# Two-layer hybrid trunk: mixer steps reordered, long scores kept in PSUM up to exp, one remainder of W_out on GpSimd

## The edit

The semaphore `a_max` now counts one for a short step and two for a long one (`score_max`). In a long step VectorE adds the mask in place in PSUM and takes the maximum from there in two reductions, one per bank; ScalarE's exp reads PSUM and writes SBUF. Before, VectorE copied or masked all of it into SBUF first. The order of the steps is changed on all three engines: the first scores come right behind the convolution and ahead of the compressed keys; pool, group 1 and convolution results are taken before the compressed scores; the long scores come ahead of the compressed scores; the compressed output moves into the attention steps. The remainder of `wout[1]` moves from VectorE to GpSimd, and that of `wout[2]` to the end of VectorE's mixer.

```diff
--- before.py
+++ after.py
@@ -322,6 +322,9 @@
         MOE = WOUT[1] + W_OUT_UNITS
         MOE2 = MOE + NE * FFN_UNITS
         HEAD = lay["band"][0]
+
+        def score_max(L, i):
+            return 6 * L + (1, 3, 4, 6)[i]
         LAY_LOADED = 16 * 12
@@ -531,6 +534,10 @@
                 for t in range(NT):
                     nc.gpsimd.tensor_tensor(rs[:, t, 0:7], ss[:, t, 0:7], C("mhalf")[:, 0:7], ALU.pow).then_inc(qk_rstd, 1)
                 rsqrt(rsc[:], ssc[:], HD, kc_ss, L + 1, kc_rstd)
+                u = Unit(WOUT[L] + 1)
+                pool.wait_ge(s_hi, u.n + 1)
+                pool.wait_ge(s_lo, u.n)
+                nc.gpsimd.tensor_tensor(u.lo[:, :], u.raw[:, :], u.hi[:, :].bitcast(F32), ALU.subtract).then_inc(s_lo, 1)
                 for t in range(NT):
                     rsqrt(rsy[:, t, 1:4], ssy[:, t, 1:4], GW, y_sq, 8 * L + 6, y_rstd)
                 for t in range(NT):
@@ -654,28 +661,15 @@
                 round_unit(act, wout[2])
                 def probs(i):
-                    act.wait_ge(a_max, 4 * L + i + 1)
+                    act.wait_ge(a_max, score_max(L, i))
+                    if i % 2 and 4 * L + i >= 2:
+                        act.wait_ge(a_T, 6 * L + (3 if i == 3 else 0))
                     for h in range(NH):
-                        n = P * (i % 2 + 1)
-                        nc.scalar.activation(sc[:, i % 2, h, 0:n], sc[:, i % 2, h, 0:n], ACT.Exp,
-                                             bias=mx[:, i, h:h + 1], accum_out=sm[:, i, h:h + 1]).then_inc(a_exp, 1)
-
-
-                act.wait_ge(cs_in, L + 1)
-                nc.scalar.activation(scc[:], scc[:], ACT.Exp).then_inc(cs_exp, 1)
-                probs(0)
-
-                act.wait_ge(mix_done, 6 * (L + 1))
-
-                def square_y(t, m):
-                    nc.scalar.activation(junk[:, :], xn[:, t, m * GW:(m + 1) * GW], ACT.Square,
-                                         accum_out=ssy[:, t, m:m + 1]).then_inc(y_sq, 1)
-
-                for n in range(6):
-                    square_y(n // 3, n % 3 + 1)
-                    act.wait_ge(y_sq, 8 * L + n + 1)
-                act.wait_ge(cT_psum, L + 1)
-                nc.scalar.copy(pcT[:].rearrange("p t q -> p (t q)"), bank[7][:, 0:NT * P]).then_inc(cT_ready, 1)
+                        if i % 2:
+                            o, s = sc[:, 1, h, :], bank[2 + h % 2][:, h // 2 * S:(h // 2 + 1) * S]
+                        else:
+                            o = s = sc[:, 0, h, 0:P]
+                        nc.scalar.activation(o, s, ACT.Exp, bias=mx[:, i, h:h + 1], accum_out=sm[:, i, h:h + 1]).then_inc(a_exp, 1)
                 def copy_probs(i):
@@ -686,13 +680,28 @@
                             act.wait_ge(a_o, k)
                         nc.scalar.copy(pT[:, kt], bank[4 + kt][:, :].rearrange("p (h q) -> p h q", h=NH)).then_inc(a_Tr, 1)
+                def square_y(t, m):
+                    nc.scalar.activation(junk[:, :], xn[:, t, m * GW:(m + 1) * GW], ACT.Square,
+                                         accum_out=ssy[:, t, m:m + 1]).then_inc(y_sq, 1)
+
+                probs(0)
+                copy_probs(0)
+                act.wait_ge(mix_done, 6 * L + 2)
+                for n, (m, t) in enumerate([(3, 0), (3, 1), (2, 0), (2, 1), (1, 0), (1, 1)]):
+                    if m == 1:
+                        act.wait_ge(mix_done, 6 * (L + 1))
+                    square_y(t, m)
+                    act.wait_ge(y_sq, 8 * L + n + 1)
+                act.wait_ge(cs_in, L + 1)
+                nc.scalar.activation(scc[:], scc[:], ACT.Exp).then_inc(cs_exp, 1)
+                probs(1)
+                act.wait_ge(cT_psum, L + 1)
+                nc.scalar.copy(pcT[:].rearrange("p t q -> p (t q)"), bank[7][:, 0:NT * P]).then_inc(cT_ready, 1)
+                copy_probs(1)
                 k = 3 * L + 1
-                copy_probs(0)
-                for i in (1, 2):
+                for i in (2, 3):
                     probs(i)
                     copy_probs(i)
-                probs(3)
-                copy_probs(3)
                 split_hi(k, k, Y_ORDER[0:6])
                 for t in range(NT):
@@ -884,20 +893,20 @@
                     t = i % 2
                     dve.wait_ge(a_s, 4 * L + i + 1)
+                    mask = bc(C("causal"), 1, 2)
+                    if t:
+                        src = [bank[2 + e][:, :].rearrange("p (m k) -> p m k", m=2) for e in range(2)]
+                        settle(*[tt(s[:, :, P:S], s[:, :, P:S], mask, ALU.add) for s in src])
+                        for e in range(2):
+                            V.tensor_reduce(mx[:, i].rearrange("p (m e) -> p e m", e=2)[:, e], src[e], AX_X, ALU.max,
+                                            negate=True).then_inc(a_max, 1)
+                        return
                     if 4 * L + i >= 2:
-                        dve.wait_ge(a_T, 6 * (L if i >= 2 else L - 1) + [4, 6, 1, 3][i])
-                    b0 = 2 * (i % 2)
-                    n = P * (t + 1)
-                    done = []
-                    for e in range(2):
-                        src = bank[b0 + e][:, 0:2 * n].rearrange("p (m k) -> p m k", m=2)
-                        dst = sc[:, t].rearrange("p (m e) k -> p e m k", e=2)[:, e]
-                        if t:
-                            done.append(V.tensor_copy(dst[:, :, 0:P], src[:, :, 0:P]))
-                        done.append(tt(dst[:, :, n - P:n], src[:, :, n - P:n], bc(C("causal"), 1, 2), ALU.add))
-                    settle(*done)
-                    V.tensor_reduce(mx[:, i, :], sc[:, i % 2, :, 0:P * (t + 1)], AX_X, ALU.max, negate=True).then_inc(a_max, 1)
+                        dve.wait_ge(a_T, 6 * L + (1 if i else -2))
+                    settle(*[tt(sc[:, 0].rearrange("p (m e) k -> p e m k", e=2)[:, e, :, 0:P],
+                                bank[e][:, 0:S].rearrange("p (m k) -> p m k", m=2), mask, ALU.add) for e in range(2)])
+                    V.tensor_reduce(mx[:, i, :], sc[:, 0, :, 0:P], AX_X, ALU.max, negate=True).then_inc(a_max, 1)
                 dve.wait_ge(pr_ready, 10 * L + 4)
@@ -962,35 +971,39 @@
                 for j in range(2):
                     tt(hidp[:, j, :, 0:NCMP], bc(hx[:, j], 1, NH), bc(hz[:, j], 1, NH), ALU.mult).then_inc(hid_ready, 1)
                 rest_unit(dve, wout[0])
+                scores(0)
                 dve.wait_ge(kcvc_psum, L + 1)
                 link(V.tensor_copy(kcs[:, 0, :], bank[4][0:CP, 128:192]))
                 link(tt(kcs[:, 1, :], kcs[:, 0, :], kcs[:, 0, :], ALU.mult))
                 V.tensor_reduce(ssc[:], kcs[:, 1, :], AX_X, ALU.add).then_inc(kc_ss, 1)
                 tt(vbd[:], bc(bank[4][:, 192:256], 1, NH), bc(C("blk"), 2, HD), ALU.mult).then_inc(vbd_ready, 1)
+                dve.wait_ge(conv_psum, L + 1)
+                tt(xn[:, :, 3 * GW:4 * GW], bank[3][:, :].rearrange("p (t d) -> p t d", t=NT), pr[:, :, BG:BG + GW],
+                   ALU.mult).then_inc(mix_done, 1)
                 dve.wait_ge(kc_rstd, L + 1)
                 link(V.scalar_tensor_tensor(kcs[:, 2, :], kcs[:, 0, :], rsc[:, 0:1], gkc[0:CP, :], ALU.mult, ALU.mult))
                 for i in rope(kcs[:, 2, :], C("ccos", CP), C("csin", CP), [krp[:, i, :] for i in range(4)]):
                     i.then_inc(kc_ready, 1)
-                rest_unit(dve, wout[1])
+                dve.wait_ge(poolY_psum, L + 1)
+                tt(xn[:, :, 2 * GW:3 * GW], bank[2][:, :].rearrange("p (t d) -> p t d", t=NT), bc(psc[:, :], 1, NT),
+                   ALU.mult).then_inc(mix_done, 1)
                 dve.wait_ge(kcT_psum, L + 1)
                 for e in range(2):
                     V.tensor_copy(kcT[e * HD:(e + 1) * HD, e, :], bank[4][0:HD, 256:256 + CP]).then_inc(kcT_ready, 1)
-
-                dve.wait_ge(conv_psum, L + 1)
-                tt(xn[:, :, 3 * GW:4 * GW], bank[3][:, :].rearrange("p (t d) -> p t d", t=NT), pr[:, :, BG:BG + GW],
-                   ALU.mult).then_inc(mix_done, 1)
+                dve.wait_ge(sgu_psum, L + 1)
+                for g in range(NH):
+                    V.scalar_tensor_tensor(xn[:, :, GW + g * HD:GW + (g + 1) * HD],
+                                           bank[5][:, :].rearrange("p (t d) -> p t d", t=NT)[:, :, g * HD:(g + 1) * HD],
+                                           cols[:, SGB_ROW + L * NH + g:SGB_ROW + L * NH + g + 1], pr[:, :, U0 + g * HD:U0 + (g + 1) * HD], ALU.add,
+                                           ALU.mult).then_inc(mix_done, 1)
                 dve.wait_ge(cs_psum, L + 1)
-                for t in range(NT):
-                    i = tt(scc[:, t], bank[6][:, t * P:(t + 1) * P].rearrange("p (h n) -> p h n", h=NH),
-                           bc(C("cmask")[:, t * CP:(t + 1) * CP], 1, NH), ALU.add)
-                    count[0] += 1
-                    i.then_inc(dve_order, 1)
-                dve.wait_ge(dve_order, count[0])
```

(145 more changed lines are left out.)

## What the kernel has to compute

```python
for layer in range(2):
    hn = rms_norm(x, attn_norm_g[layer])
    proj = hn @ w_in                      # 1024 x 2188: q, kc, vc, ks, vs, kw, vw, gates, u, v, pool, conv
    # group 0: attention, 4 heads of 64, gated sum of three branches
    #   o_c: softmax(q . compressed keys) @ compressed values    (15 blocks)
    #   o_s: softmax(q . k_sel, causal) @ v_sel                  (256 keys: every block is selected)
    #   o_w: softmax(q . k_win, causal) @ v_win                  (window 512 > 256 keys)
    # group 1: u * (w_s @ rms_norm(v) + b_s)    group 2: pooled differences @ pool_w * scale
    # group 3: bg * short causal convolution of cg * hin
    y = concat([rms_norm(g) for g in groups])         # per group of 256 columns
    x = x + y @ w_out
    x = x + (swiglu(rms_norm(x)) if layer == 0 else top-2-of-8 expert swiglu(rms_norm(x)))
```

## Baseline

| | |
|---|---|
| median of 3 runs | 1468.49 us (1468.01 to 1471.29) |
| profiled execution | 1468.15 us, span 1466.3 us |
| TensorE (PE) busy | 1429.5 us, 97% |
| VectorE (DVE) busy | 1145.1 us, 78% |
| ScalarE (ACT) busy | 945.1 us, 64% |
| GpSimd (POOL) busy | 57.3 us, 4% |
| chain that ended last | PE 93%, DVE 3%, DMA 2%, ACT 1% |
| `wlo` by VectorE, L356 | 404 times, mean 2286 ns |

### Profiler output for the unedited kernel

How to read it: one execution, slowest core, us unless ns; L and a number is a source line. 1 busy time by engine, 2 the same in 40 slices (tenths; PEclk the granted TensorE clock), 3 DMA queues, 4 the chain that set the end, 5 groups by cost and what they waited for, 6 DMA issues and landing times.

```text
span 1466.3 us, 19152 instructions
## 1 busy us (share of the span) xinstructions
PE 1429.5 (97%) x6836; PEld 1186.4 (81%) x6836; DVE 1145.1 (78%) x949; ACT 945.1 (64%) x834; POOL 57.3 (4%) x81
## 2 busy tenths in 40 slices
PE   7979999999989999999999999999999999999998
PEld 5868888888877888888888888888888888888886
DVE  4585555555577698888988889889888888888887
ACT  5355434344445577777777777777777777777774
POOL 3002000000010000000000000000000000000000
PEclk9989999999999999999999999999999999999999
DMA  9728555554531499999999999999999999999994
GB/s 362 221 86 234 179 196 182 189 193 152 189 114 58 168 365 382 372 386 377 376 329 379 371 365 407 370 325 389 377 368 387 379 372 321 390 376 356 412 397 152
DMA packets 194939, 440.07 MB, mean 300 GB/s; under 512 B 7240, under 2 KB 9536, under 8 KB 194768
## 3 DMA queue, kind: packets, MB, share of 16 engines
q1 hardware_dynamic: 191088, 426.41, 79.6%
q0 software_dynamic: 3808, 13.08, 3.8%
HBM read 433.17 MB, written 6.29 MB: 300 GB/s over the span
## 4 chain that ended last, share of the span: by engine, by line
PE 93%; DVE 3%; DMA 2%; ACT 1%; issue 0%; SPq 0%; POOL 0%; DVEq 0%; ACTq 0%
PE bank L389 28%; PE bank L391 28%; PE bank L390 28%; DMA raw<-in_w_in 2%; PE bank L1565 2%; DVE wlo L356 1%; PE bank L1518 1%; PE bank L1686 1%; PE bank L1687 1%; PE bank L1356 0%; PE bank L1327 0%; ACT qk L671 0%; PE bank L1461 0%; PE bank L1450 0%; PE bank L1474 0%
## 5 line engine op out<-in xcount | busy, mean ns | idle before, releaser
L356 DVE TENSOR_TENSOR wlo<-raw,whi 128x2048 fp32r<-128x2048 f32 (+1 forms) x404 | 922.2, 2286 | 215.9 <-ACT whi L351 215.7
L351 ACT ACTIVATE whi<-raw 128x2048 fp32r<-128x2048 f32 (+1 forms) x404 | 773.4, 1915 | 397.6 <-PE bank L391 385.4
L389 PE MATMUL bank<-whi,xTh 128*128 128x512 f32 (+1 forms) x1360 | 534.5, 393 | 5.9 <-issue 3.4
L391 PE MATMUL bank<-whi,xTl 128*128 128x512 f32 (+1 forms) x1360 | 527.5, 388 | 0.0
L390 PE MATMUL bank<-wlo,xTh 128*128 128x512 f32 (+1 forms) x1360 | 526.6, 387 | 0.0
L389 PEld LDWEIGHTS bank<-whi,xTh 128*128 128x128 f32 x1360 | 256.0, 188 | 59.3 <-DVE wlo L356 5.5
L391 PEld LDWEIGHTS bank<-whi,xTl 128*128 128x128 f32 x1360 | 255.8, 188 | 53.6
L390 PEld LDWEIGHTS bank<-wlo,xTh 128*128 128x128 f32 x1360 | 256.0, 188 | 50.0
L389 PE MATMUL bank<-whi,gTh 128*128 128x512 f32 x544 | 212.6, 391 | 0.0
L391 PE MATMUL bank<-whi,gTl 128*128 128x512 f32 x544 | 211.8, 389 | 0.0
L390 PE MATMUL bank<-wlo,gTh 128*128 128x512 f32 x544 | 211.7, 389 | 0.0
(11 more groups left out here) (229 smaller groups left out, 551.0 us busy)
## 6 DMA issues: line engine op xcount, KB each, us to landing
raw<-in_expert_w SPq DMA_DIRECT2D x336, 1024.0 KB, 6.7
raw<-in_ffn_w SPq DMA_DIRECT2D x42, 1024.0 KB, 5.0
raw<-in_w_in SPq DMA_DIRECT2D x16, 1024.0 KB, 5.8
raw<-in_w_out SPq DMA_DIRECT2D x8, 1024.0 KB, 8.5
big<-in_cmp_w POOLq DMA_DIRECT2D x4, 1024.0 KB, 8.9
ct<-in_consts SPq DMA_DIRECT2D x1, 1381.0 KB, 14.7
raw<-in_w_in SPq DMA_DIRECT2D x2, 560.0 KB, 18.1
x<-in_x SPq DMA_DIRECT2D x1, 1024.0 KB, 5.1
```

The source lines that it names most:

```text
L351: nc.scalar.activation(u.hi[:, 0:n], u.raw[:, 0:n], ACT.Copy).then_inc(s_hi, 1)
L356: nc.vector.tensor_tensor(u.lo[:, 0:n], u.raw[:, 0:n], u.hi[:, 0:n].bitcast(F32), ALU.subtract).then_inc(s_lo, 1)
L389: nc.tensor.matmul(o, xh, wh, start=start, stop=False)
L391: return nc.tensor.matmul(o, xl, wh, start=False, stop=stop)
```

## Forecast, written ahead of the run

The prediction took the mixers to be bound by short steps handed between VectorE, ScalarE and TensorE, with TensorE waiting. Its terms summed to 2 to 4 us over two layers, taken as 2.7: 1465.8 us, range 1462.3 to 1469.0 us.

## On the chip

Run time stayed within half a per cent, up by 0.47%.

The changed kernel is slower: 1475.61 us (median of 6 runs, 1474.39 to 1476.85) against 1468.99 us (median of 6, 1467.42 to 1471.29), a ratio of 1.0047 with a 95% interval of 1.0037 to 1.0058. The profiled execution took 1474.65 us, its span is 1472.8 us against 1466.3 us.

The account below looks back on a forecast made before the run.

Parts of the forecast that it names:

- a remainder on GpSimd is free because TensorE wants it 30 us later: Mixer: one W_out remainder, 2.20 us on the chain after the compressed keys, goes to GpSimd; TensorE wants it some 30 us later.
- The price of the operation: GpSimd's time for the moved remainder: no row showed GpSimd at 128x2048, and the forecast gave no duration.
- The rival: Mixer: GpSimd stretches VectorE's short steps, idle near 87 us halves the clock; some 2.5 us a layer, 1471 us; slower 0.10.
- The clock: TensorE's granted clock, 0.50 at 80 to 85 us, may stay up there as TensorE has more to do.
- the new idle that the forecast feared near 87 us: TensorE in the mixer: a new idle of 4 us near 87 us may cost clock later.
- a remainder off the chain: Mixer: the 2.20 us W_out remainder between the compressed keys and their copy leaves VectorE's chain.
- copies gone: Long steps: copies to SBUF fall away, two of 0.41 us each step; the maximum becomes two reductions of the same 1.2 us.
- squares and long scores put ahead of compressed steps: Mixer, given back: long scores (1.1 us) ahead of compressed scores (1.97 us); squares (about 0.54 us each) still before compressed exp.
- second attention product: Layer 0 mixer: the second attention product starts near 97 instead of 98.96 us.
- the 1 to 2 us forecast for layer 0: Layer 0 mixer: the last attention product would end about 1 to 2 us earlier than its 108.3 us.

## Review

### Why the prediction was wrong

The forecast was a gain of about 2.7 us, 1465.8 us; the kernel became slower by 6.6 us, 1475.61 us. **The main cause is the remainder moved to GpSimd.** While GpSimd runs its 128x2048 subtraction (4.49 us), VectorE's scaling of the compressed keys stands still for 4.51 us instead of 0.27, in each layer, and TensorE's next step in the mixer waits for those keys. With only that subtraction moved back to VectorE the kernel took 1466.22 us instead of 1475.61, 0.9979 times the kernel before instead of 1.0047.

- **The step that failed: a remainder on GpSimd is free because TensorE wants it 30 us later.** The forecast looked at who waits for the result and not at what runs beside it. The operation moved alone into the old order gave 1.0040 times the time before, although it takes 2.20 us off the chain per layer. Started one step later, behind the scaled and rotated keys, the same operation left the time at 1466.55 us. The forecast's "TensorE wants it only some 30 us later" is true and beside the point. The "SBUF — State Buffer" page of the Trainium skill, section "Who interferes with whom", states that a VectorE instruction with two SBUF inputs contends with a GpSimd instruction that reads SBUF. It states that a VectorE instruction with at most one SBUF input, outside the two-port modes, does not. And it states that the order of issue decides which of the two blocks. For this subtraction the traces agree: with one operand taken from PSUM the scaling is at 0.27 us beside GpSimd and the rotation behind it, two SBUF operands, takes 4.37 us; with half the columns on GpSimd the block is 2.35 us beside 2.33. In all of them GpSimd was issued first; the other order was not run. The rule doesn't hold for every GpSimd operation, and there the measurement decides: beside GpSimd's power of 128x3 elements (0.85 us) a VectorE product of two SBUF tensors took its usual 0.16 us.
- **The price of the operation was left open, and could have been had.** The forecast said that no row showed GpSimd at this width. Measured: 4.49 us, against 2.28 us on VectorE. The "GPSIMD Engine Reference" page of the Trainium skill, section "Elementwise — side-by-side cycle accounting", has 4497 ns against 2293 ns for an add of 2048 fp32 elements; the trace agrees within 15 ns (means of 4484 and 2291 ns in the changed kernel), and with GpSimd started later the operation took 4.53 us.
- **The rival was named, too small and too unlikely.** The forecast's way to a slower kernel was GpSimd stretching VectorE's short steps together with a halved clock, 2.5 us a layer, 1471 us, and slower had one chance in ten. The real block is 4.24 us a layer in one instruction, and it falls on the chain that ends last.
- **The clock.** The forecast hoped it might stay up at 80 to 85 us. In the changed kernel TensorE stood idle 5.9 us for the keys, the granted clock fell to 0.50 at about 79.4 us and stayed there till about 96.5 us; the long scores took 2.08 us instead of 1.13. With 20 idle matmuls put into that wait, and the block left as it was, the scores took 1.13 us and the kernel 1472.37 us: of the 9.4 us that the subtraction on GpSimd costs beside the new order, some 2 to 3 are clock, the rest is the block. With the subtraction on VectorE the clock did stay up longer, till about 82.3 us, and the new idle that the forecast feared near 87 us came: 4.06 us, from 86.3 to 90.4 us, all of it at 0.50.
- **The new order and the steps in PSUM: right in sign, and in size over both layers.** The terms (a remainder off the chain, copies gone, squares and long scores put ahead of compressed steps) were summed to 2 to 4 us. With the new order and the subtraction on VectorE the kernel gained about 3 us (0.9979, interval 0.9969 to 0.9988). Its second attention product starts at 98.27 us where about 97 had been forecast, in an execution that came to the mixer 0.27 us later; the gain per layer was 0.8 and 2.5 us by the two tails, against the 1 to 2 us forecast for layer 0. The two layers of this kernel differ with the clock: the compressed scores took 1.97 us in layer 0, where it is low for some 13.7 us, and 1.31 us in layer 1, low for some 10.2 us. With GpSimd started later it is the other way round (1.10 us and a tail of 31.70, then 1.75 and 33.49).
- **Outside the mixers nothing moved, but for the router.** The dense part took 317.2 to 317.3 us in every one of the eight profiles. The stretch from W_out to the first expert product took 2.24 us more than before. GpSimd's block doesn't explain it: the new order without GpSimd has 41.74 us too, the old order with GpSimd 39.45 us, and the kernel that scales the keys from PSUM, blocked as it is, 39.44 us. What is seen is the clock. Windows of 5 us of the kernel before, then of the changed kernel:

```profile
485.00:490.00 5.00, 3.94 (x27) 3.45 (x26) 1.99 (x12) 5.00 (x9) 2.41 (x5) 0.91 0.68 271
490.00:495.00 5.00, 4.55 (x20) 3.58 (x18) 3.87 (x16) 0.82 (x3) 0.00 (x0) 0.75 0.46 186
495.00:500.00 5.00, 4.79 (x35) 4.57 (x36) 4.59 (x18) 3.20 (x8) 0.00 (x0) 1.00 0.01 3
```

```profile
490.00:495.00 5.00, 3.94 (x22) 3.54 (x21) 1.83 (x11) 4.97 (x8) 2.43 (x5) 0.74 0.66 262
495.00:500.00 5.00, 5.00 (x18) 4.32 (x18) 2.86 (x14) 0.49 (x2) 0.00 (x0) 0.50 0.37 150
500.00:505.00 5.00, 5.00 (x30) 4.52 (x29) 4.12 (x17) 1.65 (x4) 0.00 (x0) 0.73 0.01 3
```

Read by 1 us, the clock is low for 3.4 us before and for some 10 us in the changed kernel, in both behind an idle of little over 1 us on TensorE. Over the eight profiles this stretch is 39.4 to 39.5 us in three, 40.1 in one and 41.6 to 41.8 in four. It may differ between executions of one kernel: with the new order and the subtraction on VectorE, the two longest of ten executions, 1467.4 us, have a mean clock of 0.985 and 0.986, the other eight, 1464.2 to 1467.0 us, 0.988 or 0.989. Why the low stretch lasts longer in some stays open; each kernel has one profile.

### What to carry to other kernels

Before work goes to an idle GpSimd, list the VectorE instructions that will run beside it and what they read: beside the elementwise subtractions measured here (2.33 and 4.49 us) each one with two SBUF tensors waited till GpSimd was done, so place such an operation beside PSUM readers and reductions, by a semaphore if need be, and never ahead of a short VectorE step on the critical chain. In a profile such a wait hides in busy time: look for one instruction whose duration is far above its kind's and whose end falls on the end of a GpSimd operation. When two edits come as one, time each alone before judging either; here they were worth about -3 us and, beside the other, +9 us.

### What the runs showed of the hardware

- A held-up VectorE instruction is recorded as running: the 32x64 scaling shows 4.51 us and no idle time before it, and ends 0.07 us after GpSimd's operation, sooner than its own 0.27 us.
- Not every GpSimd operation does this. In the changed kernel GpSimd takes 0.85 us for a power of 128x3 elements, and VectorE's product of two SBUF tensors of 128x4 runs wholly inside that time: issued 0.18 us behind it, it takes 0.16 us, as it does beside an idle GpSimd (0.16 us at 101.27 us), and is done 0.51 us before GpSimd. Layer 1 shows the same (448.38 and 448.55 us). What sets the power apart from the subtraction, the number of elements or the kind of work, no run shows.

```profile
93.82 0.85 POOL L512 TENSOR_TENSOR rsy<-ssy,ct 128x3 f32<-128x3 f32 x1
...
94.00 0.16 DVE L848 TENSOR_TENSOR cf<-cf,gates 128x4 f32<-128x4 f32 x1
```

- Halving the hold-up did not shorten the clock's low stretch at the long scores: with 3.7 us of idle on TensorE they took 2.08 us as with 5.9 us; with 1.4 us (the 20 idle matmuls) they took 1.13 us.
